# Attention: the values' products ahead of the turnings in each round

### What is the reference?

```python
def stick_breaking_attention(q, k, v):
    """A[t,s] = beta[t,s] * prod_{s<j<t} (1 - beta[t,j]), s < t."""
    ...
    def block(args):
        i, qi = args
        z = jnp.einsum('bhqd,bhkd->bhqk', qi, kh).astype(jnp.float32) * scale
        q_pos = i * QBLK + jnp.arange(QBLK)
        strict = key_pos[None, :] < q_pos[:, None]
        log_1mb = jnp.where(strict, jax.nn.log_sigmoid(-z), 0.0)
        after = lax.cumsum(log_1mb, axis=3, reverse=True) - log_1mb
        a = jnp.where(strict, jnp.exp(jax.nn.log_sigmoid(z) + after), 0.0)
        return jnp.einsum('bhqk,bhkd->bhqd', a.astype(vh.dtype), vh)
```

### Which lines change?

In each round TensorE issues the values' products of units n-6 and n-5 directly after the scores, and the turning of n-4 and n-3 behind them. Buffers, waits and the other engines' programs stay as they are.

```diff
                 for n in range(0, n_units + AV_AT, 2):
                     if n < n_units:
                         scores(n)
+                    if n >= AV_AT:
+                        gather_values(n - AV_AT)
                     if 0 <= n - T_AT < n_units:
                         turn_pair(n - T_AT)
-                    if n >= AV_AT:
-                        gather_values(n - AV_AT)
```

### What does the profiler show before the change?

How to read it: one execution, slowest core, us unless ns; L and a number is a source line. 1 busy time by engine, 2 the same in 40 slices (tenths; PEclk the granted TensorE clock), 3 DMA queues, 4 the chain that set the end, 5 groups by cost and what they waited for, 6 DMA issues and landing times. The chain is left out here.

```text
span 2548.2 us, 46051 instructions
## 1 busy us (share of the span) xinstructions
PE 2436.3 (96%) x15690; PEld 2024.1 (79%) x15691; DVE 1435.3 (56%) x1843; ACT 1186.4 (47%) x2115; POOL 548.8 (22%) x654
## 2 busy tenths in 40 slices
PE   9999999999999999999999999799999999999992
PEld 7888888777777788887888888688877888888882
DVE  5221344598898844444343434758988655565654
ACT  5221211387887611233232321447877645465643
POOL 1000011377777400000000000012222211112112
PEclk9999999999999999999999999899999999999996
DMA  7443322304210143423232322549999765586758
GB/s 264 149 149 117 107 87 112 100 31 175 76 36 23 50 158 104 190 63 98 92 116 91 106 84 91 193 150 386 388 380 364 259 229 204 192 289 202 282 176 307
DMA packets 146480, 424.76 MB, mean 167 GB/s; under 512 B 22602, under 2 KB 31306, under 8 KB 145328
## 3 DMA queue, kind: packets, MB, share of 16 engines
q1 hardware_dynamic: 131952, 387.93, 41.3%
q0 software_dynamic: 14400, 35.05, 5.7%
HBM read 339.65 MB, written 100.66 MB: 173 GB/s over the span
## 5 line engine op out<-in xcount | busy, mean ns | idle before, releaser
L1899 DVE TENSOR_TENSOR moe_w_lo<-moe_w_lo_raw,moe_w_hi (+1 forms) x256 | 298.5, 1221 | 61.1 <-ACT moe_w_hi L1895 55.4
L704 POOL TENSOR_TENSOR stick_weight<-stick_left 128x512 f32<-128x512 f32 (+3 forms) x320 | 288.5, 911 | 87.1 <-DVE stick_left L838 71.3
L1895 ACT CAST moe_w_hi<-moe_w_lo_raw (+1 forms) x256 | 255.3, 1052 | 51.5 <-DMA moe_w_lo_raw<-in_w 26.1
L838 DVE TENSOR_TENSOR_SCAN stick_left<-stick_z_ps,stick_left,stick_any_row 128x512 f32<-128x512 f32 x192 | 236.1, 1270 | 28.4 <-ACT stick_z_ps L799 26.7
L799 ACT ACTIVATE stick_z_ps<-stick_z_ps 128x512 f32<-128x512 f32 (+3 forms) x320 | 168.2, 536 | 62.5 <-PE stick_z_ps L747 45.9
L77 PE MATMUL exp_g_ps<-moe_w_hi,exp_x_hi 128*128 x376 | 151.7, 404 | 11.1 <-DVE exp_x_lo L2429 11.1
L807 ACT COPY stick_weight_t<-stick_t_ps 128x512 f32<-128x512 f32 (+3 forms) x320 | 152.0, 531 | 12.9 <-PE stick_t_ps L765 11.8
L77 PE MATMUL proj_z_ps<-proj_w_hi,proj_h_hi 128*128 128x512 f32 x384 | 151.8, 395 | 2.5 <-DVE proj_h_lo L411 2.5
L2453 DVE TENSOR_TENSOR moe_w_lo<-moe_w_lo_raw,moe_w_hi 128x1024 f32 (+1 forms) x128 | 148.2, 1221 | 8.8 <-ACT moe_w_hi L2409 8.8
L77 PE MATMUL exp_y_ps<-moe_w_hi,exp_h_hi 128*128 128x512 f32 x376 | 150.4, 400 | 2.3 <-DVE exp_h_lo L2449 2.3
L79 PE MATMUL proj_z_ps<-proj_w_hi,proj_h_lo 128*128 128x512 f32 x384 | 150.1, 391 | 0.0
(11 more groups left out here) (318 smaller groups left out, 5646.8 us busy)
## 6 DMA issues: line engine op xcount, KB each, us to landing
moe_w_lo_raw<-in_w SPq DMA_DIRECT2D x384, 512.0 KB, 12.9
proj_w_lo_raw<-in_w_in SPq DMA_DIRECT2D x40, 256.0 KB, 6.3
proj_xs<-in_x SPq DMA_DIRECT2D x16, 512.0 KB, 4.5
qt_scratch<-proj_qk_out SPq DMA_DIRECT2D x16, 512.0 KB, 2.9
kt_scratch<-proj_qk_out SPq DMA_DIRECT2D x16, 512.0 KB, 2.8
mix_q<-qt_scratch SPq DMA_DIRECT2D x16, 512.0 KB, 5.5
mix_out_xs<-in_x SPq DMA_DIRECT2D x16, 512.0 KB, 4.4
x_scratch<-mix_out_xs SPq DMA_DIRECT2D x16, 512.0 KB, 3.0
```

The lines of the kernel that those rows point to most:

```text
L704: nc.gpsimd.tensor_tensor(weight[:, n % W_SLOTS, 0:keys], row[:, c * BANK + 1:c * BANK + keys + 1], row[:, c * BANK:c * BANK + keys], ALU. ...
L838: nc.vector.tensor_tensor_scan(row[:, c * BANK:c * BANK + keys][:, ::-1], back, any_row[:, 0:keys], start, ALU.mult, ALU.bypass).then_inc( ...
L1895: nc.scalar.copy(self.w13_hi[:, self.w13_at(e, i)], self.w13_raw[:, self.w13_at(e, i)]).then_inc(self.w13_cut, 1)
L1899: ops.tensor_tensor(self.w13_lo[:, self.w13_at(e, i)], self.w13_raw[:, self.w13_at(e, i)], as_f32(self.w13_hi[:, self.w13_at(e, i)]), ALU. ...
```

### How fast was the old version?

| what | us |
|---|---|
| time, median of 3 runs (lowest to highest) | 2548.67 (2547.68 to 2550.94) |
| the profiled execution's own time | 2550.09 |
| its span in the profile | 2548.2 |
| attention stage, window of the trace | 484 to 860, 376.0 |
| busy in this window: TensorE matmuls | 360.80 |
| VectorE | 330.99 |
| ScalarE | 302.08 |
| GpSimd | 288.96 |

### What was expected?

In the attention stage TensorE has hardly a gap and VectorE's scans are nearly as full; the moved wait adds 56 us in full rounds and 10 in shorter ones, plus 66, giving 2614 us, range 2588 to 2638.

### What happened to the run time?

Run time went up by 2.5%.

The kernel after the change takes 2612.34 us (median of 4 runs, 2610.02 to 2616.31), the one before 2548.18 us in the same comparison. The ratio is 1.0252, with a 95% interval of 1.0234 to 1.0269: about 64 us slower.

What follows compares the result with a forecast made beforehand.

Steps and rivals of the forecast that it cites:

- The values' cycle: Attention stage: values, turning, ScalarE's copy, values close a loop of 2.9 to 3.1 us a round, not 2.5; 56 us.
- The sigmoids' loop: ScalarE orders a round's second sigmoid behind the copy, delaying its scan; spans two rounds, about 2.9 a round, adds little.
- the forecast's main cost: The values' wait for ScalarE's copy in the attention stage: 112 rounds with 512 keys at 0.5 us each, 56 us.
- The shorter rounds: Attention stage: 48 rounds with shorter copies, often covered by the scores, at 0.2 us each, 10 us.
- The rival: Copy just fits behind scores; values fill part of TensorE's waits (28.9 and 4.0 us); near 2535 us; faster 4%.

### Why was the prediction right in its time, and where its steps were off?

The change made the kernel 64 us slower (2548.18 to 2612.34 us). In a round TensorE takes the scores of one pair of units, the values of an older pair and the turning of a pair in between (the transposes of its weights into PSUM). The turning now stands behind the values' products, and so ends about a microsecond later in its round. Two chains hang on ScalarE's copy of the turned weights out of PSUM, and both became longer than a round allows. The values themselves need that copy, and ScalarE takes the second sigmoid of each round only behind it, which delays a scan and with it the scores two rounds on. The number that shows it: with the values taken a round later and both sigmoids ahead of the copy, which opens both chains, the changed order took 2538.96 us and the old one 2539.20 us.

- **Direction and time.** The forecast was 2614 us, slower, with 66 us more in the attention stage: 56 from 112 rounds with 512 keys and 10 from 48 shorter ones. Measured were 64 us, and the trace has 62 of them between the first and the last scores. That the total came so close is luck: as the next points show, the first term was too large and the second too small by about the same 11 us.
- **The values' cycle (values, turning, copy, values) at 2.9 to 3.1 us a round instead of 2.5.** The mechanism was right, the length at the lower edge: 2.90 or 2.91 us. Two parts of the sum were off and cancelled. The hand-over from ScalarE to TensorE, put at 0.1 to 0.3 us, was 0.05, and the values overlap the turning by 0.06 us, not by the 0.17 taken from the scores. The size was off in two other places. The 2.5 us before the change was a single round; the rounds concerned took 2.30 us on average. And the cycle has its full length only where two pairs in a row have 512 keys, which is 72 rounds and not 112. They rose from 165.3 to 210.2 us, so this term measured 45 us, not 56. With both sigmoids ahead of the copy, where only this cycle is left, the changed order cost 50.7 us (2593.49 against 2542.78 us in the old order with the same edit).
- **The sigmoids' loop (copy, second sigmoid, scan, scores), which "adds little".** This step failed. Its length was about right, 2.80 us a round in the one chain read from the trace against the forecast 2.9. But a loop that is nearly as long as the first is a second full price waiting behind it. By itself it cost 62.6 us (the values a round later: 2611.75 us in the changed order, 2549.19 in the old), more than the values' cycle. Beside the cycle it still cost 19 us (2612.34 against 2593.49 us with the sigmoids ahead of the copy). Taking away the forecast's main cost alone, by taking the values a round later, brought back 0.6 us.
- **The shorter rounds at 0.2 us each, 10 us, for the values' wait.** The rounds outside the 72 rose by 21.0 us, and not for that reason: with the values' cycle alone they cost 3.8 us, so it is the sigmoids' loop that holds them. Alone, that loop slowed the rounds whose scores have 512 keys by 34.8 us in all and the 48 shorter ones by 26.4. In the chain read from its trace a short round in between saved nothing; that this is so in every shorter round was not followed.
- **The rival, a copy that just fits behind the scores, so that the values fill TensorE's waits for scans and weights and the time falls to 2535 us.** The copy does not fit: it ends about 1.1 us after the turning, and the values then wait 0.42 to 0.47 us for it where the scores had not waited themselves. The waits for GpSimd's weights did vanish, but they were 4.0 us.

The waits had a regular look, one gap in every full round. The Trainium skill, in "Perfetto Trace Analysis", section "Optimization Strategy", says of such consistent bubbles that they can mean too little SBUF or PSUM for the next tile. No run here gave the scores more than their four PSUM slots, or the turned weights a second PSUM buffer, so it stays open whether that would have helped. What the runs show is that the 64 us also went without any buffer made larger, by the order in which two engines took the work.

### What carries over to other kernels?

In a software pipeline, moving a step on one engine also moves what every other engine does behind its result: walk each chain around until it meets itself, divide by the rounds that it spans, and compare it with the round. Take the round's average over the stage, not one round, and count only the rounds in which all steps of the chain are long. List every chain that comes out longer than the round, since opening one leaves the others: here one edit gave back 0.6 us, the other 19, and both together all of it. Taking a result one round later needed no larger buffer here, as six slots were there already. And where one engine serves two others, the order in which it does so is worth a look: with the sigmoids, which VectorE waits for, ahead of the copy, the changed order gained 19 us and the old one 6.

### What was not expected?

- A gap of about 0.17 us in the weight loads, for which the profile shows no other engine (it is named "issue"), stands behind the values' products in either order: ahead of the turnings in the changed order (27.6 us in 158 places) and ahead of the scores in the old one (15.8 us in 79 places before the change). It looks like a cost of the new order, and is not: with both loops open the two orders take 2538.96 and 2539.20 us.
- In the old order, too, the sigmoid behind the copy had a price: taking both sigmoids ahead of it gave 0.9976 of the time (0.9966 to 0.9986), with the scores' idle time for scans down from 40.8 to 14.6 us.
